# A decoder layer on one Trainium2 core: VectorE's and ScalarE's orders inside the mixer step are permuted

### What is the reference?

```python
proj = rms_norm(x) @ w_in                     # q, k, v, z, xbc, dt, gate logits
# attention, 8 heads: two softmaxes per head, their difference weighs the values
q = _rms_norm(q, q_g) * 64**-0.5;  k = _rms_norm(k, k_g)
p = softmax(q_blk @ k.T + bias);   diff = p[:, :, 0] - lam * p[:, :, 1];   o = diff @ v
# Mamba-2, 8 groups of 4 heads: 4-tap convolution, silu, then chunks of 128 tokens
xs, bm, cm = split(silu(conv(xbc) + conv_b))
cb    = c_chunk @ b_chunk.T
mix   = cb[..., None] * decay * dt
y     = mix @ x_chunk + (c_chunk @ state) * exp(acum) + d_skip * x
state = state * exp(a_end) + b_chunk.T @ (x_chunk * w_end)
y     = _rms_norm((y * silu(z)).reshape(b, s, 8, -1), norm_g)
```

### What was edited?

Nothing is added or removed; four places of the hand-written orders are permuted.

```diff
@@ ScalarE, start of a step
                     silu(2)
-                    split(i, 6)
                     silu(3)
                     act.preload_act_table_set("natural_log_exp_and_others")
+                    split(i, 6)
                     make_decay(0)
@@ ScalarE, late in a step
                     softmax_exp(3)
+                    take_y(0, 7)
                     norm_y(2, 0)
                     if more:
                         tap(i + 1, 1)
-                        take_y(0, 7)
                         split(i + 1, 4)
                     else:
-                        take_y(0, 7)
                         ...
@@ VectorE, first third of a step
                     taps(i, 3)
+                    masked_cb(0)
                     split(i, 6)
-                    masked_cb(0)
                     make_mix(0)
                     split(i, 7)
                     split(i, 8)
-                    norm_qk(0)
                     next_state(0)
                     sum_y(0)
-                    split(i + 1, 0)
+                    norm_qk(0)
                     masked_cb(1)
                     make_mix(1)
+                    split(i + 1, 0)
+                    norm_qk(1)
                     silu_z(0)
-                    norm_qk(1)
                     gate_y(0)
                     logits(0)
```

### Where does the old version spend its time?

How to read it: one execution, slowest core, us unless ns; L and a number is a source line. 1 busy time by engine, 2 the same in 40 slices (tenths; PEclk the granted TensorE clock), 3 DMA queues, 4 the chain that set the end, 5 groups by cost and what they waited for, 6 DMA issues and landing times.

```text
span 1870.4 us, 27360 instructions
## 1 busy us (share of the span) xinstructions
PE 1831.9 (98%) x8657; PEld 1298.2 (69%) x8657; DVE 1128.1 (60%) x1371; ACT 943.0 (50%) x1312; POOL 359.9 (19%) x401
## 2 busy tenths in 40 slices
PE   8999999999999999999999999999999999999998
PEld 6887887887888888887655665566556655665563
DVE  7767867867867333448654565456545654565456
ACT  5676676666667222325454455445544554455441
POOL 1322332332330000013111112111211121112010
PEclk9999999999999999999999999999999999999999
DMA  6232232232241222458999999999999999999998
GB/s 203 86 123 93 82 132 93 76 129 101 81 138 57 93 99 97 154 196 323 418 419 421 422 422 421 422 421 421 421 421 421 421 421 422 421 422 420 422 419 347
DMA packets 95377, 520.06 MB, mean 278 GB/s; under 512 B 13522, under 2 KB 20858, under 8 KB 45032
## 3 DMA queue, kind: packets, MB, share of 16 engines
q1 hardware_dynamic: 87672, 501.08, 67.3%
q0 software_dynamic: 6944, 16.30, 2.3%
q10 hardware_dynamic: 720, 2.16, 0.3%
HBM read 511.52 MB, written 25.51 MB: 287 GB/s over the span
## 4 chain that ended last, share of the span: by engine, by line
PE 81%; DMA 11%; DVE 4%; issue 2%; ACT 1%; SPq 0%; DVEq 0%; ACTq 0%
PE bank L1929 18%; PE bank L1301 15%; PE bank L1687 10%; DMA big<-in_w 10%; PE bank L1960 7%; PE bank L1331 7%; PE bank L1969 6%; PE bank L1952 2%; DVE w_lo L2535 2%; PE bank L1376 2%; PE bank L1359 1%; PE bank L1872 1%; DVE x_lo L2547 1%; PE bank L1443 1%; DMA keep<-in_b 1%
## 5 line engine op out<-in xcount | busy, mean ns | idle before, releaser
L2535 DVE TENSOR_TENSOR w_lo<-big,w_hi 128x2048 fp32r<-128x2048 f32 x141 | 321.7, 2291 | 205.3 <-ACT w_hi L2222 205.3
L2222 ACT ACTIVATE w_hi<-big 128x2048 fp32r<-128x2048 f32 x141 | 268.8, 1918 | 230.7 <-DMA big<-in_w 206.5
L1960 PE MATMUL bank<-big,keep 128*64 128x512 f32 x896 | 203.3, 598 | 0.0
L2535 DVE TENSOR_TENSOR w_lo<-keep,w_hi 128x2048 fp32r<-128x2048 f32 x48 | 109.9, 2292 | 103.4 <-ACT w_hi L2222 102.8
L1301 PE MATMUL bank<-h_hi,wm_hi 128*128 128x512 f32 x408 | 168.6, 413 | 0.0
L1301 PE MATMUL bank<-h_hi,wm_lo 128*128 128x512 f32 x408 | 159.5, 391 | 0.0
L1301 PE MATMUL bank<-h_lo,wm_hi 128*128 128x512 f32 x408 | 159.1, 390 | 0.0
L2222 ACT ACTIVATE w_hi<-keep 128x2048 fp32r<-128x2048 f32 x48 | 92.2, 1921 | 105.7 <-DMA keep<-in_w 96.1
L1960 PEld LDWEIGHTS bank<-big,keep 128*64 128x64 f32 x896 | 59.9, 136 | 117.3 <-issue 117.2
L1929 PE MATMUL bank<-w_hi,x_hi 128*128 128x512 f32 x480 | 134.4, 402 | 3.7 <-DVE w_lo L2535 3.7
L1929 PE MATMUL bank<-w_lo,x_hi 128*128 128x512 f32 x480 | 128.9, 390 | 0.0
(11 more groups left out here) (401 smaller groups left out, 3628.3 us busy)
## 6 DMA issues: line engine op xcount, KB each, us to landing
big<-in_w SPq DMA_DIRECT2D x290, 1024.0 KB, 13.4
keep<-in_w SPq DMA_DIRECT2D x94, 1024.0 KB, 14.1
big<-in_w_mix SPq DMA_DIRECT2D x72, 512.0 KB, 3.3
keep<-in_w_tail SPq DMA_DIRECT2D x44, 512.0 KB, 3.3
keep<-in_x SPq DMA_DIRECT2D x8, 512.0 KB, 4.8
aux<-acum_rows SPq DMA_DIRECT2D x16, 256.0 KB, 3.8
big<-acum_rows SPq DMA_DIRECT2D x16, 256.0 KB, 3.6
keep<-y_tok SPq DMA_DIRECT2D x4, 1024.0 KB, 13.2
```

The costliest lines, as they stand in the source:

```text
L1960: ins = pe.matmul(bank[2 * (c // 2)][r, :], x_s[:, n % 4, CS * (n // 4):CS * (n // 4 + 1)], raw[s][:, c * 512:(c + 1) * 512], start=False, ...
L2222: act.activation(w_hi[:, s], raw[r], ACT.Copy).then_inc(hi_ready, 1)
L2535: dve.tensor_tensor(w_lo[:, s], raw[r], w_hi[:, s].bitcast(F32), ALU.subtract).then_inc(lo_ready, 1)
```

### What were the times without the change?

| | us |
|---|---|
| median of the three timed runs | 1873.24 |
| the profiled execution's own time | 1872.48 |
| its span | 1870.4 |
| TensorE busy | 1831.9 (98%) |
| VectorE busy | 1128.1 (60%) |
| ScalarE busy | 943.0 (50%) |
| GpSimd busy | 359.9 (19%) |
| one mixer step, from turn_xb(0) to turn_xb(0) | 68.66 |

### Did it help?

Slower: a run takes 0.85% more time than it did.

Four runs of the changed kernel gave a median of 1888.51 us (1886.69 to 1888.72), four of the kernel before on the same chip 1872.37 us (1871.08 to 1873.26). The ratio is 1.0085, with a 95% interval of 1.0067 to 1.0102. The profiled execution of the changed kernel took 1888.67 us, with a span of 1886.6 us.

The account below looks back on a forecast made before the run. TensorE, busy for 98% of the span, was taken as the bound. Eight steps at 1.7 us lost make 13.6 us on 1872.48, or 1886.1 us; the forecast for the median was 1886.5 us, range 1874 to 1891.5.

Parts of the forecast that it names:

- cb(0): On TensorE, the earlier fourth silu removes a wait: 0.1 us a step gained (0 to 0.20), swallowed by later waits.
- take_y: On ScalarE, take_y ahead of norm_y(2): both inputs arrive nearly together, TensorE waits for neither, so no effect.
- Step 1: With the split moved away, GpSimd's L648 takes about 1.04 us and make_mix(1) ends at 200.1 to 200.5.
- Steps 2 and 3: VectorE's split ends at 201.9, norm_qk(1) at 203.0 to 203.2, gate_y(0) about 204.0; scores(0) up to 0.2 us late.
- Step 4: ScalarE's norm_y(0) waits for gate_y(0), delaying the copy behind it; VectorE's split of piece 1 is 0.6 us late.
- Step 5: SyncE issues the table of make_seg(3) 3.8 us later, at 202.6; GpSimd's L648 starts at about 206.4.
- Step 6: GpSimd's make_seg(3) blocks VectorE's split of piece 1, then L1102 of make_diff(0); VectorE is now 2.0 us late.
- From lateness to TensorE: cb(2) loses 0.8 us, turn_diff(2) 2.0 - 0.3 = 1.7 us; only the largest counts, 1.7 us a step.
- no collision: Rival, chance 0.12: VectorE only 0.6 us late, loss 0.3 us a step, 1875.5 us.
- Full collision: Rival, chance 0.13: both GpSimd instructions block in full, VectorE 2.7 to 2.9 us late, 2.5 us a step, 1893 us.

Follow-up runs that it names:

- silu only: Kernel before with the fourth silu and its table load ahead of ScalarE's split 6, and masked_cb(0) ahead of VectorE's: 1871.39 us, ratio 0.9995.
- best mix: Changed kernel with split(i + 1, 0) back ahead of masked_cb(1), and take_y behind norm_y(2) in the last step alone: 1871.25 us, ratio 0.9989.
- longer make_seg(3): The triangle multiply of make_seg(3) run twice: 1879.80 us in the kernel before, 1896.38 us in the changed kernel.
- empty make_seg(3): Changed kernel with both GpSimd instructions of make_seg(3) on one column of each head's 128, table still late: 1877.53 us, ratio 1.0028.

### Why was the prediction right?

I said 1886.5 us, and the runs give 1888.5 us, slower by more than 0.2%. The mechanism that decides, the late split and the moved make_seg(3), is the one of the forecast, but two of its steps failed (cb(0) and take_y), and errors of size offset each other in part. A slip of the sum comes on top: 1886.1 and the 0.8 us to the median make 1886.9, not 1886.5. Step by step:

- *cb(0)*. I took 0.1 us a step of the possible 0.20; it is all 0.20 ("silu only", "best mix"). That it is swallowed by the later waits is the first step that failed. In the changed kernel turn_xb to cb(0) takes 0.44 to 0.45 us in every step of the loop, where it took 0.68 to 0.69 in six of the seven before. VectorE's lateness is counted from cb(0), and its masked_cb(1) waits for TensorE's cb(1), which comes 13.94 us after cb(0) in both kernels; so the late work too starts from the earlier cb(0), and the gain stays.
- *Step 1, GpSimd's relief.* L648 of make_seg(2) took 1.04 us. Over all steps its durations are now 1031/1038/1041 ns (min, median, max), where the maximum was 2040. make_mix(1) ended at 200.54 in the old clock, at the late end of 200.1 to 200.5.
- *Steps 2 and 3.* The split ended at 202.10 (I took 201.9, with 202.1 as the bound), norm_qk(1) at 203.11 (203.0 to 203.2), and scores(0) loaded on time in this step, though not in all. gate_y(0) ended at 204.32, not 204.0: silu_z(0) took 0.83 us beside the third instruction of make_xs(1), for which I had left no room.
- *Step 4, the order's share*, was mis-sized by this: 0.92 us late instead of 0.6.
- *Step 5.* The table was issued at 202.84 (202.6) and L648 started at 206.42 (206.4).
- *Step 6, the collision*, came where I put it, but cost 1.2 us instead of 1.4. The split was blocked for only 0.27 us since it came later itself, and L651 was paid by the one-column L1100 ahead of L1101, not by L1102: I had skipped it because it is so short. The errors of steps 4 and 6 offset each other, which is luck: 2.1 us late, where I had 2.0.
- *From lateness to TensorE.* In the step above cb(2) lost 0.91 (0.8) and turn_diff(2) 1.77 (1.7), and the largest lateness did count alone. But over the seven steps of the loop turn_diff(2) lost 2.0 us on average, 0.3 more than my term; less the 0.2 that stay as a gain at cb(0) this is the 1.79 us by which a step is longer. That 1.7 and 1.79 lie so close is luck again: one error hides the other.
- *take_y, "nothing"*, is the second step that failed. I looked at the two inputs in the loop only. In the loop the new place is worth 0.4 us a step once VectorE is late, since turn_diff(3) waits for the bank; in the last step it costs 0.9 to 1.1 us, late VectorE or not. So the changed kernel's last step is 2.7 us longer: 1.62 us at turn_diff(2) and 1.08 us between it and the product with the values.

The collision was built on the reading that the second of VectorE and GpSimd waits for a whole instruction. The Trainium skill, "SBUF — State Buffer", section "SBUF: two separate sides", states this of GpSimd and of those VectorE operations that have two SBUF inputs or run in a two-port mode. The traces agree at three places, with the hand-over some 0.15 us ahead of the end that the profile gives. When the split began, 0.42 us of L648 were left, and it lost 0.27; when L1100 began, 1.06 us of L651 were left, and it lost 0.91. With the longer make_seg(3) in the kernel before, 0.92 us of the second multiply were left (it ended at 206.16 + 2.65 = 208.81), and the split lost 0.77. At half speed each would have lost about half of what was left.

The rival "no collision", at 1875.5 us, proved to be underpriced: with an empty make_seg(3) the first gate comes 5.3 us later than before and the kernel takes 1877.5 us, since the order's lateness was at least 0.3 us larger than I had it. "Full collision", at 1893 us, did not come.

### What carries over to other kernels?

When a call is moved on one engine, follow the queues that count its completions: here a transfer two places behind it in SyncE's fixed order moved by 4 us, and brought GpSimd's work into VectorE's busy stretch; that was worth twice the delay of the order itself. Where VectorE and GpSimd both work on SBUF, price what is left of a GpSimd instruction in full for the next VectorE operation that needs the shared ports, and don't take one as safe because it is short. And read the slack of every later need, the release of a PSUM bank among them, and the written-out last step apart from the loop.

### What did the runs show of the hardware?

- An operation of VectorE on one column (L1100, 0.16 us by itself) can wait for GpSimd as long as one on 1024 columns: it took 1.07 us. The RECIPROCAL of two columns just ahead of it took 0.15 us while, by the reading above, GpSimd's L651 held the ports; the same operation took 0.15 to 0.17 us in each of the fences above.
- The ports change hands about 0.15 us before GpSimd's instruction reads as ended, in all three places worked out above.
- Of two GpSimd instructions back to back each can block another VectorE operation. In the kernel before with the longer make_seg(3), the two multiplies read as one stretch from 206.16 to 208.81; VectorE's two-column operation ended in the middle of it, at 206.62 + 0.85 = 207.47, and the split behind it was held for the rest.
- A GpSimd instruction of four columns takes 0.21 us where one of 512 takes 1.04 (L648 in the changed kernel, the same operation in "change, empty make_seg(3)").
